# Column sums of the modulation dealt anew among the layers, with two buffers for the gate part

### What does this kernel compute?

```python
cond_x, cond_c = silu(c), silu(c_ctx)
for layer in range(4):                               # mixers: latent attention, window, convolution, latent
    mx = cond_x @ w_mod[layer] + b_mod[layer]        # 3 * 1024 values
    mc = cond_c @ w_mod[layer] + b_mod[layer]
    shift_x, scale_x, gate_x = split(mx, 3)
    shift_c, scale_c, gate_c = split(mc, 3)
    hx = rmsnorm(x, g_pre[layer]) * (1 + scale_x) + shift_x
    hc = rmsnorm(ctx, g_pre[layer]) * (1 + scale_c) + shift_c
    yx, yc = mixer(layer, hx, hc)
    x = x + gate_x * rmsnorm(yx, g_post[layer])
    ctx = ctx + gate_c * rmsnorm(yc, g_post[layer])  # not in the last layer
```

### Which lines change?

Sixteen of the third layer's column sums, those of its gate part (four panels), are made in the first layer; the second layer is left with its other 32. Since the second layer's gate part is then still to be used when the third layer's is written, the gate part gets a buffer for odd and one for even layers. In the first layer, nine of the sums are added to the block behind the rotated query parts, four behind every second copy of the values, and three in the attention. In the second layer one or two sums stand behind each group where it was three. The order of refills follows.

```diff
--- before.py
+++ after.py
@@ -93,9 +93,12 @@
 
 def column_plan(layer):
 
-    own = [(0, n) for n in range(8, 12)] if layer == 0 else []
-    order = list(range(8, 12)) + list(range(8))
-    return own + ([(layer + 1, n) for n in order] if layer + 1 < DEPTH else [])
+    gates, rest = list(range(8, 12)), list(range(8))
+    if layer == 0:
+        return [(0, n) for n in gates] + [(1, n) for n in gates + rest] + [(2, n) for n in gates]
+    if layer == 1:
+        return [(2, n) for n in rest]
+    return [(layer + 1, n) for n in gates + rest] if layer + 1 < DEPTH else []
 
 
 def streams_of(layer, n):
@@ -374,7 +377,7 @@
     given = m.vec("b_mod", (3 * layer + 2) * KD, (3 * layer + 3) * KD).unsqueeze(1).broadcast_to([P, 2, KD])
     gain = m.vec("g_post", layer * KD, (layer + 1) * KD).unsqueeze(1).broadcast_to([P, 2, KD])
     cols = m.gate_cols[:, layer % 2]
-    after(dve, v.tensor_tensor(cols, m.mod[:, :, 2 * KD:], given, ALU.add), chain)
+    after(dve, v.tensor_tensor(cols, m.mod_gates[layer % 2][:], given, ALU.add), chain)
     v.tensor_tensor(cols, cols, gain, ALU.mult).then_inc(ready.sem, ready.one())
 
 
@@ -418,20 +421,21 @@
         self.m, self.work, self.at = m, [(panel, 2 * n) for panel, _, n in work], 0
         self.taken, self.summed = m.sig("mod_panel_taken"), m.sig("mod_product_summed")
         self.before, self.panels = self.taken.total, len(work)
-        self.steps = [(panel, 2 * n, c, s, c == 1 and s == streams_of(l, n) - 1)
+        self.steps = [(panel, l, 2 * n, c, s, c == 1 and s == streams_of(l, n) - 1)
                       for panel, l, n in work for c in range(2) for s in range(streams_of(l, n))]
         self.first_steps = {panel: next(i for i, step in enumerate(self.steps) if step[0] == panel) for panel, _, _ in work}
 
     def some(self, dve, count):
         m = self.m
         for _ in range(count):
-            panel, first, c, s, ends = self.steps[self.at]
+            panel, layer, first, c, s, ends = self.steps[self.at]
             if self.first_steps[panel] == self.at:
                 dve.wait_ge(*m.loaded(panel))
             dve.wait_ge(self.summed.sem, self.summed.total)
+            whole, at = (m.mod, first + c) if first < 2 * KD else (m.mod_gates[layer % 2], first + c - 2 * KD)
             last = m.nc.vector.scalar_tensor_tensor(out=m.product[:], in0=m.slot(panel)[:, c * D:(c + 1) * D], scalar=1.0,
                                                     in1=m.cond_rows[:, s, :], op0=ALU.mult, op1=ALU.mult,
-                                                    accum_out=m.mod[:, s, first + c:first + c + 1])
+                                                    accum_out=whole[:, s, at:at + 1])
             last.then_inc(self.summed.sem, self.summed.one())
             self.at += 1
             if ends:
@@ -1738,8 +1742,8 @@
         @block.sync
         def _(sp):
             if columns:
-                columns.refill(sp, columns.panels - 4)
-                columns.refill(sp, columns.panels - 3)
+                for n in (5, 4, 3):
+                    columns.refill(sp, columns.panels - n)
 
         @block.tensor
         def _(pe):
@@ -1818,7 +1822,7 @@
                     u = step
                     h, s = units[u]
                     b, first = u % BUFS, keys(s)[0] * P
-                    if columns and u >= 2 and s == 0:
+                    if columns and (u >= 2 and s == 0 or u in (3, 7, 11)):
                         columns.some(dve, 1)
                     for q in range(NX):
                         dve.wait_ge(scored.sem, scored.at(at(u, q)))
@@ -2485,7 +2489,7 @@
                 sp.wait_ge(d_ready.sem, d_ready.at(count))
                 m.load_next(sp, panels[n])
                 if columns:
-                    for i in ((9, 10), (11,), ())[n]:
+                    for i in ((9, 10), (11, 12, 13), (14,))[n]:
                         columns.refill(sp, i)
 
         @block.tensor
@@ -2573,7 +2577,7 @@
                     dve.wait_ge(d_read.sem, d_read.at(d + 1))
                     d += 1
                 if columns:
-                    columns.some(dve, (8, 4)[n])
+                    columns.some(dve, (8, 13)[n])
             for s, g in turns:
                 dve.wait_ge(d_ready.sem, d_ready.at(d + 1))
                 nc.vector.tensor_copy(qrT[:, s, 4 * g:4 * g + 4, :], ps[4 + d % 4][:, :].rearrange("p (c t) -> p c t", c=4)) \
@@ -2585,6 +2589,8 @@
                     nc.vector.tensor_copy(v[:, t, half * 512:(half + 1) * 512], ps[4 + d % 4][:, :]) \
                         .then_inc(d_read.sem, d_read.one())
                     d += 1
+                    if columns and half:
+                        columns.some(dve, 1)
 
 
 
@@ -2641,14 +2647,11 @@
             sp.dma_start(mask[:], m.dram["band"]).then_inc(landed.sem, landed.sixteen())
 
             for n in range(3):
-                columns.refill(sp, 3 * n)
-                columns.refill(sp, 3 * n + 1)
+                columns.refill(sp, n)
                 sp.wait_ge(ready.sem, ready.at(groups.index((n, NT - 1)) + 1))
                 m.load_next(sp, panels[n])
-                if n < 2:
-                    columns.refill(sp, 3 * n + 2)
-            columns.refill(sp, 8)
-            columns.refill(sp, 9)
+            for n in range(3, 6):
+                columns.refill(sp, n)
             sp.wait_ge(gates.summed.sem, gates.sum_at((4, 3)))
             sp.wait_ge(gates.ready.sem, gates.product(3, gates.SECOND))
             m.load_next(sp, panels[3])
@@ -2741,7 +2744,7 @@
                 last.then_inc(read.sem, read.one())
                 dve.wait_ge(read.sem, read.at(g + 1))
                 if g < len(groups) - 1:
-                    columns.some(dve, 3 if g < len(groups) - 2 else 2)
+                    columns.some(dve, 2 if g in (0, 3, 6, 9) else 1)
             gates.sum_tokens(dve, "fourth")
             gates.sum_weights(dve, 3, 0)
             gates.sum_weights(dve, 4, 0)
@@ -2750,6 +2753,7 @@
                 if j >= 1:
                     columns.some(dve, 1)
                 gates.take(dve, j, gates.FIFTH)
+                columns.some(dve, 1 if j == 0 else 0)
                 gates.sum_weights(dve, 1, j + 1)
                 gates.sum_weights(dve, 2, j + 1)
                 gates.take(dve, j, gates.SEVENTH)
@@ -4621,7 +4625,8 @@
         m.gate = m.sb("gate_rows_all", [P, 2, D])
         m.scale1 = m.sb("scale1", [P, 2, KD])
         m.shift = m.sb("shift", [P, 2, KD])
-        m.mod = m.sb("mod_columns", [P, 2, 3 * KD])
+        m.mod = m.sb("mod_columns", [P, 2, 2 * KD])
+        m.mod_gates = [m.sb("mod_gate_columns", [P, 2, KD]) for _ in range(2)]
         m.gate_cols = m.sb("gate_columns", [P, 2, 2, KD])
         m.gate_rows = m.sb("gate_rows", [2 * KD, P])
         m.neg_sink = m.sb("neg_sink", [P, B_H])
```

### Where does the old version spend its time?

One profiled execution on the slowest core, in us unless ns is written; L12 is line 12 of the kernel. 1 busy time (PEld: TensorE's weight loads), 2 busy tenths in 40 slices (PEclk: granted clock), 3 DMA queues, 4 the chain that ended last, 5 costly groups with the idle time before them and its releaser, 6 DMA issues.

```text
span 1804.9 us, 20444 instructions
## 1 busy us (share of the span) xinstructions
PE 1758.0 (97%) x7613; PEld 1051.9 (58%) x7613; DVE 992.7 (55%) x2319; ACT 459.4 (25%) x1117; POOL 81.2 (4%) x94
## 2 busy tenths in 40 slices
PE   6999999999999999999999999999999999999997
PEld 3685564448654888773447845789754434344432
DVE  4886568787888888879975343378540001000001
ACT  2221342203762333312123332124021111111111
POOL 0000000000001000006500000000010000000000
PEclk9999999999999999999999999999999999999999
DMA  9546103362203253430223510443659999999994
GB/s 401 220 165 220 69 25 109 113 239 88 94 1 140 91 191 114 162 127 14 76 77 111 187 47 33 183 187 141 273 231 430 427 428 428 427 427 428 428 428 167
DMA packets 31841, 367.72 MB, mean 204 GB/s; under 512 B 3723, under 2 KB 3836, under 8 KB 6524
## 3 DMA queue, kind: packets, MB, share of 16 engines
q1 hardware_dynamic: 31740, 366.36, 51.0%
HBM read 365.26 MB, written 1.09 MB: 203 GB/s over the span
## 4 chain that ended last, share of the span: by engine, by line
PE 52%; DVE 5%; issue 1%; POOL 0%; ACT 0%; DVEq 0%; POOLq 0%; ACTq 0%
PE bank L4309 12%; PE bank L4352 6%; PE bank L1631 4%; PE bank L4330 3%; PE bank L4284 3%; PE bank L1258 2%; PE bank L3557 2%; PE bank L2264 2%; PE bank L2080 2%; PE bank L4113 2%; PE bank L1760 1%; PE bank L3304 1%; PE bank L1782 1%; PE bank L2503 1%; PE bank L3933 1%
## 5 line engine op out<-in xcount | busy, mean ns | idle before, releaser
L432 DVE SCALAR_TENSOR_TENSOR product<-slot,cond_rows 128x1024 f32<-128x1024 f32 x152 | 189.4, 1246 | 19.4 <-DMA slot<-panels_dram 13.7
L4394 DVE SCALAR_TENSOR_TENSOR hT<-hT,bank 128x512 f32<-128x512 f32 x16 | 11.0, 687 | 259.6 <-ACT hT L4429 259.6
L4352 PE MATMUL bank<-slot,hT 128*64 128x512 f32 x256 | 92.1, 595 | 0.0
L4309 PE MATMUL bank<-slot,scratch 128*64 128x512 f32 x256 | 90.6, 592 | 0.0
L2670 PE MATMUL bank<-slot,hT 128*128 128x512 f32 x192 | 82.7, 592 | 0.0
L4352 PE MATMUL bank<-late_slots,hT 128*64 128x512 f32 x208 | 70.8, 595 | 1.0 <-ACT hT L4433 1.0
L4309 PE MATMUL bank<-late_slots,scratch 128*64 128x512 f32 x208 | 69.9, 592 | 0.0
L2670 PEld LDWEIGHTS bank<-slot,hT 128*128 128x128 f32 x192 | 36.4, 190 | 45.4 <-issue 45.4
L2264 PE MATMUL bank<-slot,hT 128*128 128x320 f32 (+1 forms) x192 | 62.4, 486 | 0.0
L4396 DVE SCALAR_TENSOR_TENSOR hT<-hT,bank 128x512 f32<-128x512 f32 x16 | 11.0, 688 | 89.9 <-PE bank L4309 89.9
L4309 PEld LDWEIGHTS bank<-slot,scratch 128*64 128x64 f32 x256 | 28.7, 137 | 45.4 <-issue 45.4
(11 more groups left out here) (573 smaller groups left out, 3654.1 us busy)
## 6 DMA issues: line engine op xcount, KB each, us to landing
slot<-panels_dram SPq DMA_DIRECT2D x91, 2048.0 KB, 10.1
late_slots<-panels_dram SPq DMA_DIRECT2D x40, 2048.0 KB, 20.2
slot<-panels_dram SPq DMA_DIRECT2D x40, 1024.0 KB, 5.1
branch_slot<-panels_dram SPq DMA_DIRECT2D x9, 2048.0 KB, 23.1
slot<-panels_dram SPq DMA_DIRECT2D x4, 1536.0 KB, 6.8
mod_slot<-panels_dram SPq DMA_DIRECT2D x4, 1024.0 KB, 9.2
mod_slot<-panels_dram SPq DMA_DIRECT2D x2, 2048.0 KB, 22.8
gate_rows_all<-gate_rows_dram SPq DMA_DIRECT2D x4, 1024.0 KB, 4.6
```

Of the source, the lines that this page charges most:

```text
L432: last = m.nc.vector.scalar_tensor_tensor(out=m.product[:], in0=m.slot(panel)[:, c * D:(c + 1) * D], scalar=1.0, in1=m.cond_rows[:, s, :], ...
L4309: last = nc.tensor.matmul(ps[6 + kind][a * SLOTS:(a + 1) * SLOTS, :], xs[pair // 2 % 2][k // 4][:, k % 4, (pair % 2 * 2 + a) * SLOTS: (pai ...
L4352: last = nc.tensor.matmul(ps[4 + n][a * SLOTS:(a + 1) * SLOTS, :], hid_part(hidT, c)[:, a * SLOTS:(a + 1) * SLOTS], m.slot(expert_panel(pa ...
```

### How fast was the old version?

| | before |
|---|---|
| median of 3 runs | 1808.99 us (1806.65 to 1809.08) |
| the profiled execution | 1806.83 us, span 1804.9 us |
| PE busy | 1758.0 us (97%) |
| DVE busy | 992.7 us (55%) |
| ACT busy | 459.4 us (25%) |
| column sums on DVE | 152, 189.4 us busy, 1246 ns each |
| idle before column sums | 19.4 us, of it 13.7 us for their panels |

### Did it help?

The kernel needs nearly the same time, 0.47% more.

| | before | after |
|---|---|---|
| median | 1808.7 us of 5 runs (1806.65 to 1809.08) | 1816.84 us of 5 runs (1815.74 to 1818.62) |
| ratio after to before | | 1.0047, 95% interval 1.0032 to 1.0062 |
| the profiled execution | 1806.83 us, span 1804.9 us | 1815.74 us, span 1813.9 us |
| mean granted clock of TensorE | 0.998 | 0.995 |

The kernel became slower by 8.1 us. Forecast were 1812.3 us, 3.3 us above the 1808.99 us known at the time, and at most 1815.5 us.

What follows compares the result with a forecast made beforehand. TensorE was taken to bound every stretch the change touches. Second-layer gain 0, sums in attention and behind value copies 0, stall 3.0 us, late panels 0.3 us: 1808.99 + 3.3 = 1812.3 us, range 1810.0 to 1815.5 us.

Steps and rivals of the forecast that it cites:

- the second layer gains nothing from 16 sums less: Second layer's inputs: TensorE is busy 85.00 of 85.00 us, so removing 20 us of VectorE sums gains 0.
- the block of thirteen sums holds up the first copy of the rotated query parts: First layer, ahead of q_ropeT copies: first copy ends near 186.3 us, TensorE needs its bank at 183.45 us; stall about 3 us.
- half a microsecond within the 3 us: First layer's block of thirteen: two newly needed panels arrive just about when wanted, which may add half a microsecond.
- 0.3 us beside it: Separate term in the forecast's sum for panels that come late: 0.3 us on top of the 3.0 us stall.
- the stall is the whole cost: Behind the first layer's q_ropeT copies: nothing gives the 3 us stall back, as TensorE stays busy; 3.0 us in the sum.
- the sums behind the value copies and in the attention are free: First layer: four sums behind value copies (VectorE idles 1.03 us before each), three in attention (0.84 us idle); cost 0.
- the strongest way to another side: Second-layer panel waits or TensorE's 0.69 us gap shrink, and copies behind the long block find slack: 1808.5 us, not slower.

### Why was the prediction wrong, though its place and its sign were right?

- **Said: the second layer gains nothing from 16 sums less, as TensorE is busy all the time there.** Right. VectorE's work in the first 85 us of these inputs fell from 70.4 to 49.9 us, and TensorE was busy for all 85.00 us before and after. With the 16 sums in the first layer but no stall behind them, the kernel took 1810.43 us, not less than before.
- **Said: the block of thirteen sums holds up the first copy of the rotated query parts, and TensorE, which needs its bank, stalls for about 3 us.** The mechanism is right, the size too small: 4.27 us. Thirteen sums of 1.27 us were costed rightly. The term that was mis-sized is the wait for their panels. It was counted twice, as half a microsecond within the 3 us and as 0.3 us beside it, and even so it is too small. Ahead of its eighth sum VectorE waited 1.75 us for a panel of 1 MB, whose load was issued while one of 2 MB, issued some 4 us earlier, was still on its way. With the large load behind the panels' loads the wait was 0.21 us and the stall 2.73 us, which is close to the 2.5 us that the forecast's 3 us leave without their half a microsecond for panels.
- **Said: the stall is the whole cost, since TensorE stays busy behind it.** This is the step that failed. It took TensorE's pace behind a stall as given. Behind 4.27 us of idle time the granted clock was 0.50 for 3 us and 0.60, a mean of its two levels, for 3 us more, and the 32 value products took 2.77 us longer than before. The stall alone would have given about 1813 us (1808.7 + 4.27), within the forecast's range of 1810.0 to 1815.5 us; with the clock the time left it. With ten VectorE instructions whose results aren't used put into the kernel before, nothing moved and nothing loaded, the stall was 3.63 us, the clock stood at 0.50 for 6 us, and the kernel took 1816.08 us. With the block cut to eleven sums, the stall was 1.76 us, the clock stayed at 1.00, the same products took 14.00 us, and the kernel took 1811.88 us.
- **Said: the sums behind the value copies and in the attention are free.** Right: TensorE has no wait behind the value copies, and from the attention's first matmul to the second layer's products it takes 120.80 us before and 120.82 us after. Even eight sums behind the copies, one behind each copy, left the products at 13.90 us.
- **Said: the strongest way to another side is that the waits of the second layer shrink and the copies behind the long block find enough slack, to 1808.5 us.** This didn't come about: TensorE's wait of 0.69 us in the second layer stayed at 0.69 us, and the copies found no slack. The strongest way to a longer time, the clock, wasn't named.

The main cause of the measured 8.1 us is the long block of thirteen sums ahead of the copies. It cost 4.27 us of stall and 2.8 us of slow clock behind it, 7.1 us in one place. Cut to nine sums, with the other four a little later, the kernel took 1810.43 us, 6.4 us less. Of the last microsecond, 0.7 us are small new waits in the third layer (0.43 us) and the second block (0.27 us).

The new division with the block cut to nine still stood 2.1 us above the kernel before (ratio 1.0014, interval 1.0004 to 1.0023). Its trace has the same two waits and one more of 0.57 us in the third layer. The granted clock, averaged over all its executions, was 0.9963 for 0.9971 before, an estimated 1.4 us. This covers the 2.1 us; what made the waits, and whether the lower clock comes from the change or from chance, stays open.

### What carries over to other kernels?

Work dealt to a less busy engine is free only where it stands in the program order of that engine ahead of nothing that the critical engine needs soon: compare the end of the block with the start of the first consumer, and not busy shares of the stretch. Count a load's wait with what is already in the queue in front of it, and price a stall of TensorE of some microseconds with the slow clock behind it as well: here 4.27 us of stall cost 7.1 us, while the clock stayed up behind one of 1.76 us and the products behind it took 14.00 us for 13.90. A block that is too long by a few instructions can be split around the copy that is waited for, which here took back 6.4 us.

### What did the runs show of the hardware?

The length of an idle gap alone didn't decide whether the clock fell. Through 2.73 us it stayed at 1.00 in one profiled execution (the one whose large load was put behind the column panels). Yet in the run with the block of nine it fell behind a gap of only 2.16 us in the third layer, which stands in every kernel here (timeline of TensorE with the block of nine, then its clock, then the same matmuls of the kernel before):

```profile
766.98 2.72 PE L1262 MATMUL bank<-gT,slot 128*128 128x256 f32 x8 [2.16 <-DVE scratch L1316]
769.49 2.87 PE L1262 MATMUL bank<-short,slot 128*128 128x256 f32 x8
```

```profile
767.00:768.00 1.00, 1.00 (x5) 1.00 0.00 0
768.10:771.30 3.20, 3.20 (x9) 0.50 0.00 0
```

```profile
764.26 1.97 PE L1258 MATMUL bank<-gT,slot 128*128 128x256 f32 x8 [2.16 <-DVE scratch L1312]
766.06 1.89 PE L1258 MATMUL bank<-short,slot 128*128 128x256 f32 x8
```

The same happened at the start, behind a wait of 2.4 us for a panel that is the same in all kernels: in the kernel after, the granted clock was 0.65 between 23 and 26 us, where it was 1.00 in the kernel before. The matmuls behind the wait took 8.67 us from first to last start there and 6.97 us before, 1.70 us more, and as that execution had come to them 0.41 us earlier, it was 1.29 us behind ahead of any changed code. In the third layer it is 1.69 us (5.22 us for the two groups against 3.53 us). So a gap of 2.2 to 2.4 us costs one execution 1.7 us and another nothing.

The clock fell only after TensorE had gone on again: behind that gap it was still 1.00 for a microsecond, and then 0.50.

In the kernel after it also fell among small matmuls in the second block, where the wait just before was of only 0.69 us. There it cost nothing. The 12 matmuls that ran mostly at half clock took 4.52 us for 2.84 us before, but TensorE had to wait 1.71 us for VectorE behind them in the kernel before, and this wait was gone (TensorE's timeline after, its clock, and its timeline before):

```profile
1340.50 1.08 PE L4130 MATMUL bank<-vecs,hT 128*128 128x36 f32 x8 [0.69 <-ACT hT L4177]
1341.41 4.52 PE L4161 MATMUL bank<-hT,gate_rows_all 128*128 128x256 f32 x12
```

```profile
1341.60:1344.80 3.20, 3.20 (x8) 0.50 0.97 412
```

```profile
1332.20 2.84 PE L4157 MATMUL bank<-hT,gate_rows_all 128*128 128x256 f32 x12
1336.74 0.41 PE L4133 MATMUL bank<-chosen,x_tok 128*128 128x32 f32 x2 [1.71 <-DVE chosen L4060]
```

The spread within one kernel's runs goes with the clock. Of the 20 runs of the kernel before, the five with a mean clock of 0.998 took 1806.21 to 1807.49 us, the twelve with 0.997 took 1807.25 to 1809.32 us, and the three with less took 1808.88 to 1810.41 us. In which places their clock fell isn't known, as only one of its executions has a trace.
